# Products with v between the turned probabilities of the two heads, in both attentions of a two-layer kernel

## The edit

TensorE's step is put in another order. Before: scores of pair i, first and second turn of pair i - 2, products of pair i - 3. Now: scores of pair i, first turn of pair i - 2, products of pair i - 3, second turn of pair i - 2. The waits of each piece go with it; the other engines' programs are as they were.

```diff
+                def turned_probs(j, a):
+
+                    pe.wait_ge(att_pb if a else att_pn, base + j + 1)
+                    if 2 * j + a >= 3:
+                        pe.wait_ge(att_pt, 2 * (base + j) + a - 2)
+                    for c in range(pairs[j][2]):
+                        last = pe.transpose(PS[:, turned_bank(j, a), c * P:c * P + P],
+                                            pm[:, 2 * (j % 3) + a, c * P:c * P + P], ident())
+                    last.then_inc(att_tr, 1)
+
+                def products(j):
+
+                    h, t, n = pairs[j]
+                    pe.wait_ge(att_pt, 2 * (base + j) + 2)
+                    if j:
+                        pe.wait_ge(att_oe, base + j)
+                    for c in range(n):
+                        for a in range(2):
+                            last = mm(PS[64 * a:64 * a + 64, 6, j % 2 * P:j % 2 * P + P], pv(2 * h + a, c, n),
+                                      pt[j % depth][:, a, c, :], start=(c == 0), stop=(c == n - 1))
+                    last.then_inc(att_o, 1)
+
                 for i in range(len(pairs) + 3):
...
                         last.then_inc(att_s, 1)
-                    j = i - 2
-                    if 0 <= j < len(pairs):
-                        for a in range(2):
...
-                            last.then_inc(att_tr, 1)
-                    j = i - 3
-                    if j >= 0:
...
-                        last.then_inc(att_o, 1)
+                    if 0 <= i - 2 < len(pairs):
+                        turned_probs(i - 2, 0)
+                    if i >= 3:
+                        products(i - 3)
+                    if 0 <= i - 2 < len(pairs):
+                        turned_probs(i - 2, 1)
```

## The program it belongs to

```python
def mla_attend(qn, qr, kn, kr, v):                       # first attention, 8 heads
    s = jnp.einsum('bqhd,bkhd->bhqk', qn, kn).astype(F32) + jnp.einsum('bqhr,bkr->bhqk', qr, kr).astype(F32)
    p = jax.nn.softmax(s * ((B_NOPE + B_ROPE) ** -0.5), axis=-1).astype(v.dtype)
    return jnp.einsum('bhqk,bkhd->bqhd', p, v)
...
    def row_block(r):                                    # second attention, 16 heads
...
        s = jnp.concatenate([s_nb.reshape(bsz, H, GRID_W, n_nb), s_ctx], axis=-1)
        p = jax.nn.softmax(s, axis=-1).astype(v.dtype)
        p_nb = p[..., :n_nb].reshape(bsz, H, GRID_W, wr, WIN_C)
        return jnp.einsum('bhqrw,brqwhd->bqhd', p_nb, v_win) + jnp.einsum('bhqk,bkhd->bqhd', p[..., n_nb:], v_ctx)
```

## The kernel as it stood

| | us |
|---|---|
| time, median of 3 runs | 1865.94 (1863.74 to 1866.21) |
| span of the profiled execution | 1862.5 |
| TensorE busy in the span | 1749.2 (94%) |
| first attention, stretch 244.5 to 301.6: TensorE busy | 51.08 of 57.10 |
| second attention, stretch 917 to 986: TensorE busy | 58.24 of 69.00 |

### One profiled run, no edit

The page is one execution under the profiler, slowest core; times in us unless marked ns, Lnnn a source line. Parts: engine busy times, 40 slices in busy tenths (PEclk is TensorE's granted clock), DMA queues, the critical chain, the costliest instruction groups (busy, mean ns, idle before and its releaser), DMA issues.

```text
span 1862.5 us, 23603 instructions
## 1 busy us (share of the span) xinstructions
PE 1749.2 (94%) x9693; PEld 1045.8 (56%) x9694; DVE 979.6 (53%) x1680; ACT 462.8 (25%) x790; POOL 412.6 (22%) x233
## 2 busy tenths in 40 slices
PE   5999998989999999989988999999999999987987
PEld 2777556878788888888655443333433334322332
DVE  4864766656635434550272765454565544755413
ACT  4333356642222222252262100100010000100111
POOL 1432562442343444443550000000000000000000
PEclk8999998999999999999999999999999999989998
DMA  9345100234555542247218899999999999999995
GB/s 369 124 177 199 52 1 2 92 136 137 203 181 181 182 189 104 90 109 184 69 36 337 371 426 426 389 403 402 427 387 426 426 426 417 410 425 426 425 426 239
DMA packets 105734, 485.67 MB, mean 261 GB/s; under 512 B 26512, under 2 KB 53569, under 8 KB 77949
## 3 DMA queue, kind: packets, MB, share of 16 engines
q1 hardware_dynamic: 105144, 483.02, 65.8%
q10 hardware_dynamic: 453, 0.65, 0.1%
HBM read 482.57 MB, written 1.07 MB: 260 GB/s over the span
## 4 chain that ended last, share of the span: by engine, by line
PE 65%; DMA 8%; DVE 5%; issue 1%; POOL 1%; ACT 1%; SPq 0%; DVEq 0%; POOLq 0%; ACTq 0%
PE PS L2854 17%; PE PS L2892 11%; DMA BIG<-in_od_exp_wu 8%; PE PS L2656 5%; PE PS L2657 5%; PE PS L2660 5%; PE PS L2876 4%; PE PS L2242 3%; PE PS L2244 3%; PE PS L2243 3%; PE PS L2828 2%; PE PS L2774 1%; PE PS L2818 1%; POOL BIG L824 1%; DVE RT L1607 1%
## 5 line engine op out<-in xcount | busy, mean ns | idle before, releaser
L2854 PE MATMUL PS<-BIG,QB 128*64 128x448 f32 x1152 | 228.4, 551 | 19.4 <-DMA BIG<-in_od_exp_wu 14.8
L773 POOL TENSOR_TENSOR BIG_parts<-BIG,QB_parts 128x2048 fp32r<-128x2048 f32 x33 | 156.0, 4728 | 227.1 <-ACT QB_parts L941 226.9
L2892 PE MATMUL PS<-BIG,ZS 128*64 128x512 f32 x840 | 185.0, 593 | 2.5 <-ACT ZS L1354 2.5
L1348 ACT ACTIVATE QB<-PS 64x448 f32<-64x448 f32 x64 | 34.6, 541 | 590.1 <-PE PS L2854 590.1
L2854 PEld LDWEIGHTS PS<-BIG,QB 128*64 128x64 f32 x1152 | 83.3, 139 | 158.9 <-issue 157.6
L773 POOL TENSOR_TENSOR BIG_parts<-BIG,BIG_parts 128x2048 fp32r<-128x2048 f32 (+1 forms) x25 | 114.7, 4588 | 151.5 <-ACT BIG_parts L941 143.8
L2656 PE MATMUL PS<-HB_parts,QB_parts 128*128 128x512 f32 (+1 forms) x384 | 141.0, 373 | 0.4 <-issue 0.4
L2135 DVE STREAM_TRANSPOSE ZS<-CM 32x224 f32<-32x224 f32 x224 | 129.0, 576 | 3.3
L2159 DVE TENSOR_TENSOR CM<-QB,PS 32x448 f32<-32x448 f32 (+1 forms) x46 | 28.3, 615 | 192.8 <-ACT QB L1349 192.6
L2854 PE MATMUL PS<-BIG,HB 128*64 128x448 f32 x608 | 121.7, 557 | 7.8 <-DMA BIG<-in_od_exp_wu 4.6
L2892 PEld LDWEIGHTS PS<-BIG,ZS 128*64 128x64 f32 x840 | 63.8, 137 | 115.0 <-issue 111.9
(11 more groups left out here) (442 smaller groups left out, 3304.6 us busy)
## 6 DMA issues: line engine op xcount, KB each, us to landing
BIG<-in_od_exp_wg SPq DMA_DIRECT2D x55, 1792.0 KB, 18.6
BIG<-in_od_exp_wu SPq DMA_DIRECT2D x55, 1792.0 KB, 22.5
BIG<-in_od_exp_wd SPq DMA_DIRECT2D x50, 1792.0 KB, 19.7
BIG<-in_ada_w SPq DMA_DIRECT2D x24, 2048.0 KB, 8.2
QB<-in_od_exp_wg SPq DMA_DIRECT2D x9, 1792.0 KB, 15.7
XT<-in_od_exp_wu SPq DMA_DIRECT2D x9, 1792.0 KB, 19.6
QB<-in_od_exp_wd SPq DMA_DIRECT2D x7, 1792.0 KB, 10.7
XT<-in_od_exp_wd SPq DMA_DIRECT2D x7, 1792.0 KB, 14.6
```

The costliest lines, as they stand in the source:

```text
L773: pool.tensor_tensor(r12(w), w, r12(high), ALU.subtract).then_inc(split_l, 1)
L2854: last = mm(PS[64 * u:64 * u + 64, c, 0:GROUP], XGS[x][:, 4 * part + k, 0:64], wgu[u][:, k, GROUP * c:GROUP * c + GROUP], start=(part + k ...
L2892: last = mm(PS[64 * n:64 * n + 64, bank, :], HET[:, s % 2, k, r0:r0 + 64], half[:, a, :], start=(k == 0), stop=(k == 6))
```

## Expected

The prediction took TensorE as the engine the others wait for, in a loop through all engines for each pair. Steady second attention 1.2 us, its end 0.6 and first attention 0.8 sum to 2.6 us slower: 1868.5 us, between 1864.5 and 1872.5.

## On the chip

Change in run time: +0.19%.

| | before | after |
|---|---|---|
| time, median of 18 runs each, us | 1865.92 (1862.72 to 1866.86) | 1869.26 (1865.55 to 1871.19) |
| ratio, 95% interval | | 1.0019 (1.0013 to 1.0026) |
| span of the profiled execution, us | 1862.5 | 1867.7 |
| TensorE busy in the span, us | 1749.2 | 1753.0 |

The kernel became slower by 3.3 us, with an interval of about 2.4 to 4.9 us. The two profiled executions differ by more, 5.2 us: a run's time lies some 1.8 us above its span (1869.48 and 1867.7 us for the profiled run after the change), so the profiled run before took about 1864.3 us, an estimate, and was one of the shorter ones among the 18. In the kernel after, the scores are L2483, the turns L2460, the products L2472; the lines of the other engines kept their numbers.

The account below looks back on a forecast made before the run.

Parts of the forecast that it names:

- The loop of the second attention: Second attention, steady state: products wait for both copies, two pairs take 7.50 us instead of 7.32, 1.2 us over 13 pairs.
- The end of the second attention: Second attention, last pair: second turn and its copy stand behind the products before them and hide less, 0.6 us slower.
- The first attention: First attention: products need the second copy where the turn needed the first, 0.2 us in each of four places, 0.8 us.
- A loss of 10 us: Strongest way to slower: products wait a whole 0.54 us second copy in most of 32 pairs, 1876 us; over 0.2% slower 0.28.
- The gain of 5.7 us: Strongest way to faster: second attention's copies come early enough, GpSimd's wait goes, 1860 us; over 0.2% faster 0.10.

## Afterwards

### Why the prediction came out

The measured time, 1869.26 us, is 0.8 us above the 1868.5 us forecast and inside the range of 1864.5 to 1872.5 us. The main cause of the longer time is that the change traded one wait of TensorE for another: in the second attention its waits for GpSimd's normalising fell from 5.7 to 0.8 us, and 6.9 us of waits for ScalarE's copies of the turned probabilities came. The loop over the engines, from one pair's scores to those of the pair after next, grew from 7.32 to 7.46 us. Moving the first head's copy ahead of the exponentials, with the new order of TensorE kept, brought that loop from 7.46 to 6.97 us and the ratio to the kernel before from 1.0019 to 0.9994; the same edit in the old order left it at 7.31 us. So in the new order the copies set the pace of the second attention, and in the old order they did not.

- The loop of the second attention. The forecast took the copies where the old trace had them, let the products start 0.1 us after their end, and added products and second turn as they stood: 7.50 us for two pairs in place of 7.32 us. Measured were 7.46 us. Products plus second turn took 1.61 us, as forecast; the products started 0.05 us after the copies. The 11 steady steps grew by 0.71 us, where the forecast 0.09 us per pair would have made 1.0 us: the mechanism held and the size was put somewhat too high.
- The end of the second attention. Forecast 0.6 us, since the last pair's second turn and its copy now stand behind the products before them; measured 0.67 us (11.50 to 12.17 us).
- The first attention. Forecast 0.8 us, since the products need the second copy where the turn needed the first; the profile of the changed kernel shows 0.69 us, with the waits for these copies up from 2.1 to 3.6 us. With the new order in that attention alone it was 57.66 us, against 56.85 us before. The size is rough: with the new order in the second attention alone, the first, in its old order, took 56.23 us at a granted clock of 1.00 instead of 0.97, so the traces put the loss at 0.7 to 1.4 us.
- What the sum left out. The start of the second attention took 0.32 us more, and the forecast had no term for it beyond the 0.09 us per pair; it is not shown to come from the order, as the same start took 13.92, 13.00 and 12.93 us in three kernels with the old order there. The two attentions together make 2.39 us in the profile, the forecast 2.6 us, and the measured difference is 3.3 us (interval 2.4 to 4.9 us).
- The clock behind the attentions. In the profile the 32 products that gather the tokens ahead of the experts also took 1.31 us more at a granted clock of 0.54 instead of 0.68. That term was not in the sum either. It was 6.69 us again with the new order in the second attention alone, 5.69 us with it in the first alone, and 6.02 us with the new order in both and the earlier copy. With one profile each it stays open whether the change brings it or only the place where the clock happens to fall: in each kernel TensorE had waited 2.23 us for VectorE shortly before and then did eight short products, and the clock fell within the first microsecond of the gathering in the kernel before, just ahead of the gathering after the change, and already ahead of the eight short products with the new order in the first attention alone (those eight took 1.87 us there and 1.06 us in the other two).
- How near the total came. The sum had the mechanism of the two attentions right. That the total came within 0.8 us is in part luck: a steady loop put about 0.3 us too high stood against time that had no term, and the 0.9 us between the 2.39 us of the attentions and the measured 3.3 us stays without a shown cause.
- The other ways to end. A loss of 10 us, from a whole second copy waited for in most of 32 pairs, did not come. TensorE's waits for the copies did add up to 10.5 us over both attentions, but they stand in the place of 7.0 us of waits that went, 4.9 us for GpSimd and 2.1 us for the first copy. The gain of 5.7 us from filling GpSimd's wait did not come either, since the filler's own operands came no sooner: in the old trace the copies that the products need ended 0.08 us after the turn released by GpSimd had begun (963.55 against 963.47).

How the loss divides between the attentions is seen in the traces only. With the new order in the second attention alone the ratio was 1.0003 (0.9994 to 1.0012), in the first alone 1.0008 (0.9999 to 1.0017), and those intervals are too wide to rank the two.

### What to carry to other kernels

Before work is moved into a wait, look up when the moved work's own operands are ready: here they came almost at the moment at which the old wait ended, so the wait only changed its name, and the work that had to wait before now stood behind one more thing. When two loops through different engines are nearly as long, compare the whole loops in a steady state (7.32 us before, 7.50 us forecast and 7.46 us measured here), not the idle time ahead of one instruction. And a reorder on one engine may need its partner on another: the first head's copy, set into a stretch where ScalarE was idle for over 1.1 us, made the same order of TensorE 0.5 us faster for two pairs. Against the kernel before, that kernel's gain is not clear of the noise (ratio 0.9994, 0.9982 to 1.0005).

### What the hardware showed

TensorE's program of the old order ran the start of the second attention in 13.92 us at a granted clock of 0.75, in 13.00 us at 0.87 and in 12.93 us at 0.87, in three kernels: the kernel before, the one with the new order in the first attention alone, and the old order with the earlier copy. There TensorE had waited 3.1 us for the exponentials of the first pair, and some of the matmuls behind that wait ran at the lower level of the clock, 1.2 in place of 2.4 GHz: the scores of the fourth pair took 2.08 us in the kernel before, at a granted clock of 0.50, and 1.13 us at 1.00 with the new order in the first attention alone. The Trainium skill, in "TensorE: Matmul & The Clock Gate", section "Part 1: The HAM clock gate (the "warmup" mystery)", says that the number of slow matmuls after a cold start differs between runs of one kernel. The traces here agree in kind, with 0.9 us between the first two; but they come from different kernels, with the same program on TensorE in this stretch, and each kernel has one trace.

GpSimd needed 1.56 us for the normalising of 128x512 numbers that VectorE did in 0.49 us, 3.2 times as long (second attention, before the change):

```profile
961.20 0.49 DVE L1624 TENSOR_SCALAR BIG<-BIG,RT 128x512 f32<-128x512 f32 x1
...
961.85 1.56 POOL L824 TENSOR_SCALAR BIG<-BIG,RT 128x512 f32<-128x512 f32 x1 [2.02 <-DVE RT L1626]
```

The Trainium skill, in "Trainium Architecture — The Big Picture", section "The five engines, in one table", has GpSimd 2 times slower than VectorE on streaming elementwise work. For this operation the measurement is the larger, and it decides.
